# The second mixer's last product per tile: f32 operands read at a step of 32, bf16 result written in a row

**Profile.** One profiled execution on the slowest core, in us unless ns is written; L12 is line 12 of the kernel. 1 busy time (PEld: TensorE's weight loads), 2 busy tenths in 40 slices (PEclk: granted clock), 3 DMA queues, 4 the chain that ended last, 5 costly groups with the idle time before them and its releaser, 6 DMA issues.

```text
span 1728.5 us, 33555 instructions; the slowest of 8 cores (1700.6 to 1728.5 us)
## 1 busy us (share of the span) xinstructions
PE 1549.8 (90%) x10873; PEld 767.0 (44%) x11056; DVE 1132.9 (66%) x1665; ACT 792.3 (46%) x1063; POOL 669.2 (39%) x971
## 2 busy tenths in 40 slices
PE   3799998778787657899999999999999999999996
PEld 1345454444444424444444444444444444444443
DVE  0344445676868767694794794794794794794773
ACT  0355556566656634551541541542542542542450
POOL 1000000000000224375575575575565565565534
PEclk9899999989999877999999999999999999999999
DMA  9567877867785431971531531541541531521421
GB/s 147 99 139 131 164 144 167 199 151 185 159 195 150 141 114 50 260 205 56 199 131 55 193 144 49 195 147 50 196 146 50 195 134 63 195 99 62 157 74 49
DMA packets 100107, 235.08 MB, mean 136 GB/s; under 512 B 22368, under 2 KB 70624, under 8 KB 84448
## 3 DMA queue, kind: packets, MB, share of 16 engines
q1 hardware_dynamic: 72448, 199.37, 34.0%
q0 software_dynamic: 27488, 33.56, 14.5%
HBM read 228.70 MB, written 49.28 MB: 161 GB/s over the span
## 4 chain that ended last, share of the span: by engine, by line
PE 72%; issue 7%; DMA 7%; DVE 6%; POOL 4%; ACT 3%; SPq 1%; DVEq 0%; ACTq 0%; POOLq 0%
PE pall L666 29%; PE pall L687 16%; PE pall L527 6%; PE pall L559 5%; PE pall L574 4%; PE pall L634 4%; DMA sb_tabA<-etab 3%; PE pall L554 3%; PE pall L595 2%; DMA sb_wo<-w_o 2%; DVE sb_pt L899 2%; POOL sb_xr L1000 1%; ACT sb_pt L744 1%; DVE sb_oT L937 1%; PE pall L549 1%
## 5 line engine op out<-in xcount | busy, mean ns | idle before, releaser
L666 PE MATMUL pall<-sb_hT,sb_wu 128*128 128x512 bf16 x2746 | 619.8, 380 | 10.3 <-DMA sb_wu<-wup_d 4.6
L666 PEld LDWEIGHTS pall<-sb_hT,sb_wu 128*128 128x128 bf16 x2816 | 275.0, 98 | 336.1 <-issue 11.0
L804 ACT ACTIVATE sb_ys<-pall,sb_cst 128x512 f32<-128x512 f32 x352 | 254.6, 774 | 304.5 <-PE pall L666 282.9
L744 ACT ACTIVATE sb_pt<-pall 128x1024 bf16<-128x1024 f32 (+1 forms) x236 | 237.3, 1016 | 194.3 <-PE pall L595 193.6
L687 PE MATMUL pall<-sb_wd,sb_gT 128*128 128x512 bf16 x1383 | 303.9, 379 | 1.5
L1066 POOL TENSOR_TENSOR sb_gT<-sb_ys 128x512 bf16<-128x512 f32 x176 | 192.2, 1092 | 131.3 <-ACT sb_ys L784 131.3
L687 PEld LDWEIGHTS pall<-sb_wd,sb_gT 128*128 128x128 bf16 x1408 | 136.7, 98 | 163.9 <-issue 2.6
L949 DVE SCALAR_TENSOR_TENSOR sb_ys<-pall,sb_cst,sb_ys 128x512 f32<-128x512 f32 x176 | 131.5, 747 | 80.7 <-ACT sb_ys L804 79.7
L784 ACT ACTIVATE sb_ys<-sb_ys 128x512 f32<-128x512 f32 x176 | 110.8, 630 | 128.9 <-POOL sb_ys L1078 127.1
L1000 POOL TENSOR_TENSOR sb_xr<-sb_xr,sb_gb 128x1024 f32<-128x1024 f32 x64 | 151.3, 2365 | 44.0 <-DVE sb_xr L844 43.6
L634 PE MATMUL pall<-sb_pt,sb_vB 128*64 128x128 bf16 (+1 forms) x1176 | 107.3, 248 | 55.7 <-DVE sb_pt L899 39.1
(11 more groups left out here) (75 smaller groups left out, 1575.9 us busy)
## 6 DMA issues: line engine op xcount, KB each, us to landing
sb_wu<-wup_d SPq DMA_DIRECT2D x88, 1024.0 KB, 5.2
sb_xb<-x_d SPq DMA_DIRECT2D x24, 1024.0 KB, 7.4
sb_xr<-x SPq DMA_DIRECT2D x32, 512.0 KB, 6.6
y<-sb_xr SPq DMA_DIRECT2D x31, 512.0 KB, 2.6
wup_d<-w_up POOLq DMA_DIRECT2D x11, 1024.0 KB, 22.2
sb_xb<-xT POOLq DMA_DIRECT2D x8, 1024.0 KB, 16.0
x_d<-sb_xb SPq DMA_DIRECT2D x8, 1024.0 KB, 5.0
accT_d<-sb_oT SPq DMA_DIRECT2D x64, 128.0 KB, 5.3
```

The costliest lines, as they stand in the source:

```text
L666: mm = pe.matmul(pall[:, pair_banks(u)[half], :], lhsT=wu[k % NWU][:, kc, off + half * 128:off + half * 128 + 128], rhs=hT[t % 2][:, kc, : ...
L744: act.activation(out=pt[i % NPT][:, :, lo:512], in_=pall[:, SLOT_BANK[("S", i)]:SLOT_BANK[("S", i)] + 2, lo:512], func=AF.Exp, scale=0.125 ...
L804: act.activation(out=ys[n % NY][:, half, 0:TT], in_=pall[:, pair_banks(PAIRS_T * t + i)[half], :], func=AF.Identity, scale=col(C_CW + cc * ...
```

**Old kernel.**

| what | us |
|---|---|
| time, median of 3 runs | 1728.61 (1726.0 to 1729.06) |
| the profiled execution's own time | 1730.06 |
| its span on the slowest core (core 6) | 1728.5 |
| spans of the eight cores | 1700.6 to 1728.5 |
| PE busy in the span | 1549.8 (90%) |
| DVE busy in the span | 1132.9 (66%) |
| ACT busy in the span | 792.3 (46%) |
| POOL busy in the span | 669.2 (39%) |

**Computes.**

```python
B_PATTERNS = ((128, 1), (512, 4), (2048, 16))

def mixer_b(qb, kb, vb):
    ...
    for (w, r) in B_PATTERNS:
        ...
        o, lse = banded_attention(qr, kr, vr, slope, w // r, r)
        outs.append(...)
        lses.append(...)
    wts = jax.nn.softmax(jnp.stack(lses, 0), axis=0)
    o = jnp.sum(wts[..., None] * jnp.stack(outs, 0).astype(jnp.float32), axis=0)
    return o.astype(qb.dtype).transpose(0, 2, 1, 3).reshape(Bn, S, B_W)
```

**Modification.** Before, the product walked its elements in the order in which mixer B keeps them: the two f32 operands in a row, the bf16 result at a step of 16 elements (32 bytes). After, it walks them in the order of positions: the bf16 result in a row, the two f32 operands at a step of 32 elements (128 bytes), 16 elements and then the next start. Values, number of instructions and everything else stay as they were.

```diff
@@ -931,9 +931,9 @@
                         dve.wait_ge(oT_out[n % 4], 16 * (n // 4))
                     dst, by = oT[n % 4][:, :], rec[n % 2][:, :]
                     if GROUPS[i][1] == "b":
-                        dst = by_residue(dst)
-                        src = src.rearrange("p (r m) -> p r m", r=16)
-                        by = by.rearrange("p (r m) -> p r m", r=16)
+                        dst = dst.rearrange("p (m r) -> p m r", r=16)
+                        src = src.rearrange("p (r m) -> p m r", r=16)
+                        by = by.rearrange("p (r m) -> p m r", r=16)
                     dve.tensor_tensor(out=dst, in0=src, in1=by, op=ALU.mult).then_inc(oT_done, 1)
```

**Outcome.** New time over old: 0.9895, so faster.

The kernel after takes 1709.9 us (median of 5 runs) beside 1726.88 us for the kernel before (median of 5). The ratio is 0.9895 with an interval of 0.9871 to 0.9920: 17 us faster by these medians, 18 us by the ratio, 1%. Medians are over all executions of a kernel, while ratios leave out the slow ones, in which the cores of one die show a lower granted clock: one of the five after is such a one (1764.1 us), and the other four have a median of 1708.5 us.

What follows compares the result with a forecast made beforehand. No engine was the limit throughout the second mixer's stretch; TensorE waits for masked probabilities queued on VectorE behind the product. The product's scaled share of the chain of waits gave 1728.6 - 6.4 = 1722.2 us, range 1715 to 1731 us.

Steps and rivals of the forecast that it cites:

- Direction and place: Second mixer's last product, 32 times on VectorE: removing its stepped bf16 write makes the kernel faster, 1728.6 to 1722.2 us; chance 0.64.
- The new duration: Second mixer's last product: 2340 ns becomes 1.5 us, the middle of 0.68 and some 2.3 us, saving 0.84 us each.
- The Trainium skill's figure: Same product: 2.5 ns a column with both sources at a step of 24 words, an estimate of 1.36 us here.
- The share on the path: Chain of waits, 320 to 700 us: passes through the product for 4.7% of 380 us, 17.9 us.
- After 683 us nothing changes: Everything from 683 us on: stays as it was, no time gained or lost.
- The gain ahead of the serial loads is carried through: Store before the serial loads of the output weights starts behind one of these products, so that time carries through; no separate size.
- The scaling by share: The product's share of the chain scales with its duration: 17.9 x 0.84 / 2.34 = 6.4 us saved.
- The way to the other side: Two stepped f32 reads cost more than the stepped write, say 3.4 us, adding 8 us: 1736.7 us; slower had chance 0.14.

**Why the prediction missed, point by point.**

- **Direction and place: right.** It said that the stepped bf16 write of the second mixer's last product costs VectorE time that holds up the attention, and that removing it makes the kernel faster. The kernel went from 1726.9 to 1709.9 us. With an extra product in rows put ahead of each, so that VectorE was occupied as long as before (77.6 us beside 75), it took 1730.1 us, and the granted clock fell back from 0.975 to 0.967. This shows the main cause: **the 1.18 us of VectorE time that each of the 32 products gave back**, whatever the form of the instruction; no harm of the stepped write beyond its own duration is seen.
- **The new duration: too long.** The prediction took 1.5 us, the middle between 0.68 us (reads free) and 2.34 us (reads as dear as the write). Measured: 1.16 us. In a run that put five forms of the product side by side, two f32 operands read at 128 bytes cost 0.46 us over the 0.69 us of the same product in rows, and the bf16 write at 32 bytes cost 1.65 us. So a product saves 1.18 us and not 0.84 us. With the rest of the sum left as it stood, 17.9 x 1.18 / 2.34 = 9.0 us, or about 1719.6 us: this explains 2.6 of the 10.6 us by which the forecast saving of 6.4 us fell short of the measured 17. Another 1.7 us of the distance between 1722.2 and 1709.9 us come from the time before, 1728.6 us then and 1726.9 us with two more executions.
- **The Trainium skill's figure.** The Trainium skill, Vector Engine (DVE) Microarchitecture Reference, section on measured stream behaviour on trn2, has 2.50 ns a column for both sources at a step of 24 words, and about 75 ns per instruction, which would give an estimate of 1.36 us for 512 columns. The trace shows 1.16 us at 32 words and 1.03 us at 16 words, so the direction agrees and the size is smaller here. For a destination alone at 24 words that section has the same 2.50 ns; the 2-byte write at a step measured here took 2.34 us for 512 columns, 4.6 ns a column, which is dearer.
- **The share on the path: the step that failed.** The prediction took the product's share of the chain of waits, 17.9 us of 380, as all of the product's time that counts, and scaled it: 17.9 of 75 us, 24%. Measured, 17 of the 37.8 us given back came through, 45%. The chain follows one line of releases and counts the product only where it itself was the last to finish. VectorE takes its work in one order, so the masks, additions and copies behind the product could start earlier too, and the chain had not booked that to the product; this reading is argued from the waits, and no run separates it from the clock (next point). TensorE's waits for VectorE's masks, copies and casts from 318 to 530 us fell from 30.2 to 20.1 us (means of six cores), and the longest for a mask from 1.9 to 0.9 us or less. Its wait for the reload of the projection's inputs rose from 1.1 to 4.6 us and took part of that back: over the first stage, from the first product to the first load of the output weights, its time between matmuls fell by 6.5 us, over the whole kernel by 4.2 us.
- **The granted clock: left out.** The sum had no term for it. The six fully recorded cores show 9.9 us less TensorE busy time for the same matmuls, of the 14.1 us that their mean spans fell (1712.0 to 1697.9), and from 318 to 520 us the mean clock of these cores went from 0.94 to 0.97. That the clock follows VectorE's time is shown by the run with the extra product; that it is by itself a cause of the gain is not. With short matmuls of zero weights ahead of TensorE's waits in both kernels the clock of the kernel before rose by 0.005 at an unchanged time, and the change was still worth 18 us. A clock difference of 0.006 was left between those two kernels, so how much of the gain passes through the clock stays open.
- **After 683 us nothing changes: right.** From the last product to the last matmul of the channel mixer it took 1034.1 us before and 1033.9 us after, by the medians over the cores.
- **The gain ahead of the serial loads is carried through: right.** The prediction said so because the store ahead of the serial loads of the output weights starts behind one of these products. With the last head pair alone put back to the stepped write the kernel took 1714.5 us: the first stage stayed short, at 212.8 us (226.6 before, 214.0 after), and the second, from there to the last product, went back to 122.2 us.
- **The scaling by share has an end.** With the product wholly in rows, 0.69 us (its results then stand in the wrong order), the kernel took 1705.2 us: another 15 us of VectorE time for 4.7 us, which is not clear of the noise, and none of it in the first stage (214.1 us). There the waits for VectorE fell by another 3.0 us and the wait for the reload of the projection's inputs grew by 4.4 us, to 9.0 us.
- **The way to the other side did not come about.** It was that the two stepped reads cost more than the one stepped write and the product takes 3.4 us; together they cost 0.46 us, not the 2.7 us above a product in rows that this needed.

**What to carry to other kernels.**

Where one side of a VectorE instruction must be stepped, let it be the f32 reads and not the 2-byte write: here 0.46 us against 1.65 us for 512 elements. Where an engine works through one fixed order and others wait on it all along the stage, a share of the chain of waits can be too low a measure of what a shorter instruction is worth: here it gave 24% of the VectorE time saved and 45% came. Look too at what waits next: here a still shorter product left the first stage as long as it was, while TensorE's wait for a DMA reload grew from 4.6 to 9.0 us. And look at the granted clock of the stretch: here it rose from 0.94 to 0.97 where TensorE's many short waits became shorter, and its matmuls took 9.9 us less.

**What the runs showed of the hardware.**

- Two f32 operands read from SBUF at 128 bytes cost hardly more than one: 1155 and 1060 ns for 512 elements, 692 ns in rows. Both at 64 bytes took 1028 ns.
- A bf16 write at a step costs about as much at 64 bytes (2414 ns) as at 32 bytes (2340 ns), over three times the product in rows.
- 432 more short matmuls ahead of TensorE's waits, with a recorded busy time of some 34 us, left the time of the kernel before where it was (ratio 1.0009) while its clock rose from 0.967 to 0.972.
- With VectorE's time put back by another instruction, the mean granted clock of TensorE went back too, from 0.975 to 0.967.
